# A bidirectional encoder block on one core: transposed scores in its second kind of heads

## The chip, the core and the metric

The kernel runs on one core of a Trainium2 chip. The metric is the device time of one execution in microseconds (us). The engines are TensorE (PE: matmuls, and transposes as matmuls with an identity; PEld: its weight loads), VectorE (DVE), ScalarE (ACT), GpSimd (POOL) and SyncE (SP), which issues most transfers. Each engine runs its own program in order and meets the others through semaphores. A matmul multiplies a stationary matrix (keys or values here) with columns that move past it and adds into PSUM; "128*128 128x384" in a row means a stationary 128 by 128 matrix and 384 moving columns.

## The reference, cut to what matters

```python
# two groups (prompt, sample) of 1024 tokens, each with 16 meta tokens in front: 1040 rows of 1024
hn = rmsnorm(h, attn_norm);  proj = hn @ w_in        # q_g k_g v_g c_q c_kv k_r gates
# first kind of heads: 8 query heads of 64 over 2 key heads (grouped)
# second kind, 8 heads: queries and keys of 64 + 32 turned = 96, values of 64, from latents c_q, c_kv
s = (qn . kn + qr . kr) * 96 ** -0.5                 # every query against all 1040 keys of its group
p = softmax(s)                                       # over the keys
o_m = p @ v_m
mixed = sigmoid(g_a) * (o_g @ w_o_gqa) + sigmoid(g_b) * (o_m @ w_o_mla)
h = h + mixed @ w_out
h = h + expert_choice_ffn(rmsnorm(h))                # 16 experts, each takes the 128 tokens it scores highest
y = rmsnorm(h, final_norm)[16:]
```

Everything is float32. A matmul reads rounded words (fp32r), so the kernel splits an operand into a rounded part (hi) and the remainder (lo) and adds the products hi by hi, hi by lo and lo by hi.

## The kernel before, in words

The program is a sequence of stages: projections (0 to 340 us of the profiled execution), latents (340 to 460), attention of the first kind of heads (460 to 870), of the second kind (870 to 1420), the mix of both with the gates and the output projection (1420 to 1981), residual and router (1981 to 2222), experts (2222 to 2992). Both kinds of heads are one function, `attention` (L1157), whose five engine programs run over all units: 4 units of the first kind, (group, key head) with four query heads each, and 16 of the second, (head, group). Nothing separates the kinds: the first block of the second is interleaved with the last of the first.

A unit of the second kind has 9 chunks of queries, eight of 128 and one of 16; three chunks make a block, so three blocks a unit and 48 in all. The scores of a chunk have the queries on the partitions and 1024 keys along the row: three split passes of two halves of 512 (L1388), and for the 16 meta keys products of their own (L1405, L1407). VectorE takes the maximum of each row (L1576), GpSimd makes a bias of it (L1655), ScalarE takes the exponential with that bias and its sum (L1492). The value product needs the keys on the partitions, so TensorE transposes the probabilities, eight 128 by 128 tiles a chunk (L1418); ScalarE copies them out of PSUM rounded (L1522), and VectorE subtracts that from PSUM for the remainder (L1601). Then come the value products of the block before: per key tile one with hi (L1445) and one with lo (L1446) against values whose hi and lo lie side by side in 128 columns, and one for the meta keys (L1442). The sums of exponentials are inverted (L1589) and spread over 64 rows by three transposes (L1454). ScalarE copies the low half of the result (L1536) and these scales (L1538), VectorE adds the halves (L1610), GpSimd scales and splits the sum (L1687, L1696, L1701), and SyncE stores it in `o_t` (L1319).

Order of issue is written out by hand. On TensorE a block interleaves, per chunk, the scores of the next chunk, the transposes of this one and a third of the value products of the block before. Queries, keys and values are double-buffered by unit (`Units`, L162): SyncE loads unit u+1 when unit u begins, 14 transfers for queries and keys, then 3 for the values, between its stores. In the last unit SyncE also loads the mix's first tokens (L260) from `o_t` once their stores have landed, and behind them its first two weight pieces (L264, L267); the mix splits those (L1860, L1913) ahead of its first matmul (L1840).

## Time and profile before

| | us |
|---|---|
| median of 3 runs | 2995.32 |
| lowest and highest run | 2992.8, 2998.2 |
| profiled execution, its own time (the span of the trace) | 2992.6 |

The profile's page gives each engine's busy time, then the same in 40 slices of 74.8 us, in tenths:

```profile
PE   8999899999999999999999999999965999999994
DVE  6777767888887777676334334433345555555555
ACT  4333336888887777677223223321222445544443
POOL 0000013444443333334000000000013233332331
PEclk9999898999999999999999999999976999999997
```

The attention of the second kind lies in slices 12 to 19. PEclk is the granted clock of TensorE in tenths of full speed. The busy time of VectorE and ScalarE in this stage is above that of the stages behind it, where TensorE is about as busy. The profiled execution has no other time of its own than this span.

### The profile page before, as it was taken

The page shows a single profiled execution, that of the slowest core. Times are in us where ns is not written, and L with a number is a line of the kernel's source. Part 1 is how long each engine was busy: PE and PEld are TensorE (multiplying, and loading weights), DVE is VectorE, ACT ScalarE, POOL GpSimd, SP SyncE. Part 2 cuts the span into 40 slices and gives each one's busy share as a digit, 9 for nine tenths or more (in the row PEclk, how much of TensorE's full clock was granted, in tenths as well). Part 3 has the DMA queues.
Part 4 walks back from the last instruction along what each step waited for, and adds up shares of the span by engine and source line. Part 5 has one row for each costly group of instructions (what it writes and reads, how often), then busy time and mean ns, then how long its engine had stood idle before and what let it go on. Part 6 is the DMA issues. An engine that isn't in the chain of part 4 may idle for free. (4 is left out here: it accounts for less than half of the span.)

```text
span 2992.6 us, 56058 instructions
## 1 busy us (share of the span) xinstructions
PE 2826.5 (94%) x20084; PEld 2619.8 (88%) x20084; DVE 1820.7 (61%) x3158; ACT 1479.4 (49%) x2701; POOL 684.4 (23%) x1247
## 2 busy tenths in 40 slices
PE   8999899999999999999999999999965999999994
PEld 7888698999998888887999999988844999999994
DVE  6777767888887777676334334433345555555555
ACT  4333336888887777677223223321222445544443
POOL 0000013444443333334000000000013233332331
PEclk9999898999999999999999999999976999999997
DMA  6556592202113224443757564456655898889977
GB/s 212 158 157 191 152 377 86 71 24 72 50 33 93 75 74 108 102 125 99 225 137 228 160 203 132 144 174 197 190 138 141 198 207 199 201 203 209 207 161 260
DMA packets 529044, 461.87 MB, mean 154 GB/s; under 512 B 53458, under 2 KB 464802, under 8 KB 528880
## 3 DMA queue, kind: packets, MB, share of 16 engines
q1 hardware_dynamic: 510256, 411.74, 48.0%
q0 software_dynamic: 16256, 47.89, 7.5%
q8 instruction: 90, 1.47, 0.2%
q14 instruction: 74, 0.61, 0.1%
q10 hardware_dynamic: 2368, 0.16, 0.0%
HBM read 315.57 MB, written 144.14 MB: 154 GB/s over the span
## 5 line engine op out<-in xcount | busy, mean ns | idle before, releaser
L1576 DVE TENSOR_REDUCE t_peak<-t_s_ps 128x1 f32<-128x1024 f32 (+2 forms) x276 | 336.8, 1221 | 84.8 <-PE t_s_ps L1388 83.9
L1388 PE MATMUL t_s_ps<-t_k,t_q 96*128 96x512 f32 (+2 forms) x1392 | 379.0, 402 | 4.8 <-ACT t_probs L1492 4.8
L1840 PE MATMUL c_acc<-c_tokens,c_w_hi 128*128 128x260 f32 x2048 | 373.0, 283 | 4.5 <-DVE c_w_lo L1913 4.5
L1601 DVE TENSOR_TENSOR t_pt_lo<-t_tp,t_pt_hi 128x512 fp32r<-128x512 f32 x552 | 336.4, 650 | 36.1 <-ACT t_pt_hi L1522 35.5
L1522 ACT CAST t_pt_hi<-t_tp 128x512 fp32r<-128x512 f32 x552 | 284.7, 565 | 113.0 <-PE t_tp L1418 112.0
L1840 PEld LDWEIGHTS c_acc<-c_tokens,c_w_hi 128*128 128x128 f32 x2048 | 316.8, 189 | 4.8 <-issue 4.8
L1492 ACT ACTIVATE t_probs<-t_s_ps,t_bias 128x1024 f32<-128x1024 f32 (+2 forms) x276 | 308.2, 1117 | 22.8 <-POOL t_bias L1655 8.1
L2445 PE MATMUL e_gu<-e_x_hi,w_hi 128*128 128x260 f32 x1024 | 293.7, 287 | 0.9 <-DVE e_x_lo L2650 0.9
L2445 PE MATMUL e_gu<-e_x_lo,w_hi 128*128 128x260 f32 x1024 | 289.9, 283 | 0.0
L1840 PE MATMUL c_acc<-c_tokens,c_w_lo 128*128 128x260 f32 x1024 | 289.8, 283 | 0.0
L2445 PE MATMUL e_gu<-e_x_hi,w_lo 128*128 128x260 f32 x1024 | 289.6, 283 | 0.0
L1388 PEld LDWEIGHTS t_s_ps<-t_k,t_q 96*128 96x128 f32 (+2 forms) x1392 | 244.0, 183 | 50.9 <-issue 5.5
L1418 PE MATMUL t_tp<-ident,t_probs 128*128 128x128 f32 (+2 forms) x2208 | 285.7, 271 | 0.5 <-DVE t_pt_lo L1601 0.5
L1913 DVE TENSOR_TENSOR c_w_lo<-c_raw,c_w_hi 128x1536 fp32r<-128x1536 f32 x64 | 112.8, 1762 | 277.9 <-ACT c_w_hi L1860 277.9
L1418 PEld LDWEIGHTS t_tp<-ident,t_probs 128*128 128x128 f32 (+2 forms) x2208 | 245.0, 141 | 30.4 <-ACT t_probs L1492 5.8
L2645 DVE TENSOR_TENSOR w_lo<-w_raw,w_hi 128x2048 fp32r<-128x2048 f32 x90 | 206.3, 2293 | 100.4 <-ACT w_hi L2546 99.7
L1445 PE MATMUL t_o_ps<-t_pt_hi,t_v 128*128 128x384 f32 (+2 forms) x736 | 261.5, 360 | 0.9 <-DVE t_summed L1610 0.9
L1446 PE MATMUL t_o_ps<-t_pt_lo,t_v 128*128 128x384 f32 (+2 forms) x736 | 237.1, 327 | 0.0
L1860 ACT CAST c_w_hi<-c_raw 128x1536 fp32r<-128x1536 f32 x64 | 94.8, 1481 | 259.2 <-DMA c_raw<-in_w_o_gqa 222.5
L1655 POOL TENSOR_SCALAR t_bias<-t_peak,t_meta_max 128x1 f32<-128x1 f32 (+2 forms) x276 | 79.5, 288 | 541.9 <-DVE t_peak L1576 541.9
L2445 PEld LDWEIGHTS e_gu<-e_x_hi,w_hi 128*128 128x128 f32 x1024 | 193.6, 189 | 1.1 <-DVE e_x_lo L2650 1.1
L2445 PEld LDWEIGHTS e_gu<-e_x_lo,w_hi 128*128 128x128 f32 x1024 | 193.9, 189 | 0.0
(299 smaller groups left out, 6569.2 us busy)
## 6 DMA issues: line engine op xcount, KB each, us to landing
c_raw<-in_w_in SPq DMA_DIRECT2D x64, 512.0 KB, 5.6
w_raw<-in_w_gate SPq DMA_DIRECT2D x64, 512.0 KB, 6.9
w_raw<-in_w_up SPq DMA_DIRECT2D x64, 512.0 KB, 9.3
w_raw<-in_w_down SPq DMA_DIRECT2D x64, 512.0 KB, 4.5
c_tokens<-o_t SPq DMA_DIRECT2D x32, 520.0 KB, 6.7
c_tokens<-hn_t SPq DMA_DIRECT2D x16, 1040.0 KB, 9.3
r_mt<-mix_t SPq DMA_DIRECT2D x32, 512.0 KB, 5.2
mix_t<-c_out_hi SPq DMA_DIRECT2D x32, 260.0 KB, 2.1
```

The lines of the kernel that those rows point to most:

```text
L1388: ins = pe.matmul(s_ps[0:r, n % 2, half * 512:(half + 1) * 512], query(n, a), key(n, c, half * 512, (half + 1) * 512), start=(at == 0), st ...
L1418: ins = pe.transpose(tp[:, f % RING, t * P:t * P + r], probs[0:r, n % 2, at:at + P], ident[0:r, 0:r])
L1445: pe.matmul(o_ps[:, 0:w], v[:, p, kk, :], pt_hi[:, b % 2, kk, 0:w], start=(kk == 0), stop=False)
L1446: pe.matmul(o_ps[:, 0:w], v[:, p, kk, :], pt_lo[:, b % 2, kk, 0:w], start=False, stop=False)
L1492: act.activation(probs[0:r, n % 2, :], s_ps[0:r, n % 2, :], ACT.Exp, bias=bias[0:r, b % 2, i:i + 1], accum_out=mp[0:r, b % 2, i, META:META ...
L1522: act.copy(pt_hi[:, b % 2, half * 4:half * 4 + 4, column(n):column(n) + r], tp[:, f % RING, :].rearrange("p (t n) -> p t n", t=4)[:, :, 0: ...
L1576: dve.tensor_reduce(peak[0:r, b % 2, i:i + 1], s_ps[0:r, n % 2, :], AX_X, ALU.max).then_inc(peak_done, 1)
L1601: dve.tensor_tensor(pt_lo[span], tp[:, f % RING, :].rearrange("p (t n) -> p t n", t=4)[:, :, 0:r], pt_hi[span].bitcast(F32), ALU.subtract) ...
L1840: pe.matmul(acc[:, b, mixer, 0:W], w[:, parity, mixer, k, :], tokens[t % 2][:, part, k, cols], start=(k == 0 and at == 0), stop=(k == DK - ...
L1913: dve.tensor_tensor(w_lo[:, parity, mixer, :, :], raw[:, mixer, :, :], w_hi[:, parity, mixer, :, :].bitcast(F32), ALU.subtract).then_inc(p ...
L2445: ins = pe.matmul(gu[:, j % 2, a, 0:W], w[:, j, at:at + P], t[:, k, :], start=(k == 0 and q == 0), stop=(k == DK - 1 and q == 2))
L2645: dve.tensor_tensor(w_lo[:, j, :], raw[:, j % RAW, :], w_hi[:, j, :].bitcast(F32), ALU.subtract)\
```

## The change: what it does

`attention` becomes `grouped_attention`, which holds the first kind alone and hands its last steps on as closures (`rest`), and a new `latent_attention` for the second kind, whose programs run these closures between their own first steps. A unit has three blocks of 348, 348 and 344 queries and nine key tiles, eight of 128 keys and one of 80 rows that holds the 16 meta keys three times, at rows 0, 32 and 64. The scores of a tile come out with the keys on the partitions and the block's queries along the row, so nothing has to be transposed for the value product. The maxima are found beforehand by nine further products per block, hi by hi, with the queries on the partitions: 116 queries against 348, 348 or 344 keys. VectorE reduces each; three transposes turn a block's maxima into one row, ScalarE copies that row into row 96 of the queries, where row 96 of the keys is -1, and the third score pass contracts 97 rows. ScalarE takes plain exponentials into SBUF, copies them rounded, and VectorE subtracts, SBUF from SBUF. The values have a column of ones at 128, so row 64 of the result holds the sum of the exponentials; the value product has three passes a tile with 65, 65 and 64 stationary columns, and one for the meta tile. ScalarE evacuates a block. Once per unit a chain on GpSimd moves the row of sums to 65 rows of 16, has VectorE invert it, sends it through device memory to 64 rows, multiplies, rounds, subtracts and stores; SyncE then only loads, 16 transfers a unit for queries and keys and 4 for values. The semaphores by which SyncE and GpSimd order later stages are shared now, and the stage's waits are handed to the mix.

```diff
-        self.k = ctx.enter_context(nc.sbuf_tensor("t_k", [P, 2, 2, TOK], F32R))
-        self.v = ctx.enter_context(nc.sbuf_tensor("t_v", [P, 2, XCH + 1, 2 * VD], F32R))
+        self.k = ctx.enter_context(nc.sbuf_tensor("t_k", [P, 2, 2, KEYS], F32R))
+        self.v = ctx.enter_context(nc.sbuf_tensor("t_v", [P, 2, XCH + 1, 2 * VD + 2], F32R))
...
+                sp.dma_start(k[NOPE:QK_M, p, part, 0:SEQ].bitcast(F32), scr["kr_t"][part, g, :, 0:SEQ]).then_inc(loaded, 16)
+                sp.dma_start(meta[NOPE:QK_M, :, :], spread(scr["kr_t"][part, g, :, SEQ:TOK], 1, M_COPIES)).then_inc(loaded, 16)
...
+        if mla:
+            sp.dma_start(self.v[2 * M_AT:M_ROWS, p, XCH, VD:2 * VD].bitcast(F32), values[g, SEQ:TOK, h, 0:VD])\
+                .then_inc(self.v_loaded[p], 16)
...
+            for at in (SEQ + M_AT, SEQ + 2 * M_AT):
+                pool.wait_ge(ready, done)
+                pool.memset(self.k[QK_M:QK_M + 1, p, 0, at:at + META].bitcast(F32), -1.0).then_inc(ready, 1)
...
-            for part in PARTS:
-                values(BLOCKS - 1, part)
-            scale_rows(BLOCKS - 1)
+
+            def finish():
+                for part in PARTS:
+                    values(BLOCKS - 1, part)
+                scale_rows(BLOCKS - 1)
+            rest["tensor"] = finish
...
+def latent_attention(nc, io, scr, block, held, ident, grouped, pads_ready, mix_loads):
...
+    AHEAD, LAG = 12, 3
+    MAXES, RING, EXPS = 3, 6, 4
...
+            for n in range(N_UNITS):
+                u = GQA_UNITS + n
+                if u + 1 < len(UNITS):
+                    if n == 0:
+                        for done, value in grouped["scored"]:
+                            sp.wait_ge(done, value)
+                    else:
+                        sp.wait_ge(st_filled, TILES * BLOCKS * n)
+                    held.load_qk(sp, scr, u + 1)
...
+            sp.wait_ge(stored, 32 * (N_UNITS - 1))
+            for nb in range(mix_loads.NB):
+                mix_loads.load_tokens(sp, scr, mix_loads.first, 0, nb, 2)
+            sp.wait_ge(st_filled, TILES * BLOCKS * (N_UNITS - 1))
+            for mixer in range(2):
+                mix_loads.load_piece(sp, io, 0, mixer)
...
+            def maxima(n):
+
+                b, piece = n // 9, n % 9
+                c, j = piece // 3, piece % 3
+                p, third, _, _ = place_of(b)
+                at, r = chunk(b, c)
+                if piece == 0 and third == 0:
+                    u = GQA_UNITS + b // BLOCKS
+                    pe.wait_ge(held.qk_loaded[u % 2], held.qk_after[u])
+                if n == 0:
+                    pe.wait_ge(*grouped["exponentials"])
+                if n >= MAXES:
+                    pe.wait_ge(max_done, n - MAXES + 1)
+                pe.matmul(max_ps[0:r, n % MAXES, 0:WIDTHS[j]], q[p][0:QK_M, at:at + r],
+                          k[0:QK_M, p, 0, STARTS[j]:STARTS[j] + WIDTHS[j]], start=True, stop=True).then_inc(max_filled, 1)
+
+            def max_rows(b):
+
+                pe.wait_ge(peak_done, b + 1)
+                at_least(pe, row_done, b)
+                for c in range(3):
+                    _, r = chunk(b, c)
+                    ins = pe.transpose(row_ps[0:1, c * ROWS:c * ROWS + r], row_max[0:r, b % 2, c:c + 1], ident[0:r, 0:r])
+                ins.then_inc(row_filled, 1)
+            def scores(t):
+                b, kk = tile_of(t)
+                p, third, cols, w = place_of(b)
+                keys = slice(SEQ, SEQ + M_ROWS) if kk == XCH else slice(kk * P, (kk + 1) * P)
+                out = st_ps[0:keys.stop - keys.start, t % 2, 0:w]
+                if t >= 2:
+                    pe.wait_ge(exp_done, t - 1)
+                low = slice(TOK + cols.start, TOK + cols.stop)
+                pe.matmul(out, k[0:QK_M, p, 1, keys], q[p][0:QK_M, cols], start=True, stop=False)
+                pe.matmul(out, k[0:QK_M, p, 0, keys], q[p][0:QK_M, low], start=False, stop=False)
+                if kk == 0:
+                    pe.wait_ge(row_done, b + 1)
+                pe.matmul(out, k[0:QK_M + 1, p, 0, keys], q[p][0:QK_M + 1, cols], start=False, stop=True).then_inc(st_filled, 1)
...
+                pe.wait_ge(lo_done, t + 1)
+                if kk == XCH:
+                    pe.matmul(out, v[0:M_ROWS, p, kk, high], p_meta[:, b % 2, 0:w], start=False, stop=True)\
+                        .then_inc(multiplied, 1)
+                    return
+                at = ring_slot(t)
+                pe.matmul(out, v[:, p, kk, high], p_hi[:, at, 0:w], start=(kk == 0), stop=False)
+                pe.matmul(out, v[:, p, kk, high], p_lo[:, at, 0:w], start=False, stop=False)
+                pe.matmul(out[0:VD], v[:, p, kk, 0:VD], p_hi[:, at, 0:w], start=False, stop=False).then_inc(multiplied, 1)
+
+            for n in range(9):
+                maxima(n)
+            grouped["rest"]["tensor"]()
+            for n in range(9, AHEAD):
+                maxima(n)
+            max_rows(0)
+            pe.wait_ge(*ones_ready)
+            for done, value in grouped["banks"]:
+                pe.wait_ge(done, value)
+            for t in range(NT + LAG):
+                if t < NT:
+                    b, kk = tile_of(t)
+                    scores(t)
+                    if t + AHEAD < NT:
+                        maxima(t + AHEAD)
+                    if kk == TILES - 2 and b + 1 < NB:
+                        max_rows(b + 1)
+                if t == LAG:
+                    pe.wait_ge(*grouped["summed"])
+                if t >= LAG:
+                    values(t - LAG)
...
+                act.activation(exps[0:r, t % EXPS, 0:w], st_ps[0:r, t % 2, 0:w], ACT.Exp).then_inc(exp_done, 1)
...
+                before = tile_before(t)
+                if before is not None:
+                    act.wait_ge(multiplied, before + 1)
+                act.copy(p_hi[:, ring_slot(t), 0:w], exps[:, t % EXPS, 0:w]).then_inc(hi_done, 1)
+
+            def max_row(b):
+                p, _, cols, w = place_of(b)
+                act.wait_ge(row_filled, b + 1)
+                act.copy(q[p][QK_M:QK_M + 1, cols], row_ps[0:1, 0:w]).then_inc(row_done, 1)
+
+            def evacuate(b):
+                p, third, cols, w = place_of(b)
+                act.wait_ge(multiplied, TILES * (b + 1))
+
+                if b == 0:
+                    act.wait_ge(*grouped["split"])
+                if third == 0 and b // BLOCKS >= 2:
+                    act.wait_ge(out_chain, LINKS * (b // BLOCKS - 2) + LOW)
+                act.copy(sums[:, p, cols], o_ps[0:VD + 1, b % 2, 0:w]).then_inc(evacuated, 1)
+
+            max_row(0)
+            grouped["rest"]["scalar"]()
+            for t in range(NT + 1):
+                if t < NT:
+                    exponential(t)
+                if t >= 1:
+                    hi(t - 1)
+                b, kk = tile_of(t)
+                if kk == LAG + 1 and b >= 1:
+                    evacuate(b - 1)
+                if kk == TILES - 1 and b + 1 < NB:
+                    max_row(b + 1)
+            evacuate(NB - 1)
...
+                dve.tensor_reduce(piece_max[0:r, b % 2, c, j:j + 1], max_ps[0:r, n % MAXES, 0:WIDTHS[j]], AX_X, ALU.max)\
+                    .then_inc(max_done, 1)
...
+                dve.tensor_tensor(p_lo[:, at, 0:w], exps[:, t % EXPS, 0:w], p_hi[:, at, 0:w].bitcast(F32), ALU.subtract)\
+                    .then_inc(lo_done, 1)
...
+            for n in range(9):
+                peaks(n)
+            grouped["rest"]["vector"]()
+            for n in range(9, AHEAD):
+                peaks(n)
+            for t in range(NT + 1):
+                if t + AHEAD < NT:
+                    peaks(t + AHEAD)
+                if t >= 1:
+                    lo(t - 1)
+                n, at = t // (BLOCKS * TILES), t % (BLOCKS * TILES)
+                if at == 10 and 1 <= n < N_UNITS:
+                    invert(n - 1)
+            invert(N_UNITS - 1)
+        @block.gpsimd
+        def _(pool):
+            for done, value in grouped["scored"]:
+                pool.wait_ge(done, value)
+            for p in range(2):
+                pool.memset(k[QK_M:QK_M + 1, p, 0, 0:TOK].bitcast(F32), -1.0).then_inc(ones_ready[0], 1)
+                pool.wait_ge(ones_ready[0], held.PREPARED + 1 + p)
+            for landed, value in grouped["stored"]:
+                pool.wait_ge(landed, value)
+            for n in range(N_UNITS):
+                _, g, h = UNITS[GQA_UNITS + n]
+                p = n % 2
+                pool.wait_ge(evacuated, BLOCKS * (n + 1))
+                pool.dma_start(total[:, :], sums[VD:VD + 1, p, :].rearrange("o (a c) -> o a c", c=16)).then_inc(relayed, 16)
+                pool.wait_ge(inverse_done, n + 1)
+                pool.dma_start(scr["inverse_t"][n, :].rearrange("(a c) -> a c", c=16), inverse[:, :]).then_inc(relayed, 16)
+                pool.wait_ge(relayed, RELAYS * n + INVERSE)
+                pool.dma_start(factor[:, :], spread(scr["inverse_t"][n, :], 0, VD)).then_inc(relayed, 16)
+                pool.wait_ge(relayed, RELAYS * n + FACTOR)
+                pool.tensor_tensor(sums[0:VD, p, :], sums[0:VD, p, :], factor[:, :], ALU.mult).then_inc(out_chain, 1)
+                pool.wait_ge(out_chain, LINKS * n + SCALED)
+                at_least(pool, stored, 32 * n)
+                pool.tensor_copy(o_hi[:, :], sums[0:VD, p, :]).then_inc(out_chain, 1)
+                pool.wait_ge(out_chain, LINKS * n + HIGH)
+                pool.tensor_tensor(o_lo[:, :], sums[0:VD, p, :], o_hi[:, :].bitcast(F32), ALU.subtract).then_inc(out_chain, 1)
+                pool.wait_ge(out_chain, LINKS * n + LOW)
+                for part, tile in enumerate((o_hi, o_lo)):
+                    pool.dma_start(scr["o_t"][1, part, g, h * VD:(h + 1) * VD, :], tile[:, :].bitcast(F32)).then_inc(stored, 16)
+            pool.wait_ge(stored, 32 * N_UNITS)
...
             load_pieces(0, 1)
+            sp.wait_ge(*attended["stored"])
...
-                    if t == 0 and isinstance(m, int) and m == 0 and b == 1:
-                        pe.wait_ge(*attended["summed"])
-                        pe.wait_ge(*attended["scaled_rows"])
+                    if t == 0 and isinstance(m, int) and m == 0:
+                        for done, value in attended["front_banks" if b == 0 else "back_banks"]:
+                            pe.wait_ge(done, value)
```

## Rows read from the trace of the kernel before

**Rows 1.** The page's first part: engine, busy us, share, instructions.

```profile
PE 2826.5 (94%) x20084; PEld 2619.8 (88%) x20084; DVE 1820.7 (61%) x3158; ACT 1479.4 (49%) x2701; POOL 684.4 (23%) x1247
```

**Rows 2.** Stretches table: stretch, length, busy PE, PEld, DVE, ACT, POOL, PEclk, DMA, GB/s.

```profile
870.00:1420.00 550.00, 536.72 (x3477) 464.97 (x3475) 391.66 (x687) 398.43 (x867) 208.67 (x558) 0.99 0.36 95
```

**Rows 3.** Waits of PE in 870 to 1420: us in total, times, longest.

```profile
PE t_tp L1405 <- DMA t_k<-kr_t: 7.5, 7, 5.6
```

**Rows 4.** Timeline of PE: start us, duration us, instruction, count, [idle before <- releaser].

```profile
870.14 0.18 PE L1405 MATMUL t_tp<-t_k,t_q 96*128 96x32 f32 x1
...
1393.85 0.18 PE L1405 MATMUL t_tp<-t_k,t_q 96*128 96x32 f32 x1
...
1420.28 0.48 PE L1840 MATMUL c_acc<-c_tokens,c_w_hi 128*128 128x260 f32 x2 [4.47 <-DVE c_w_lo L1913]
```

**Rows 5.** Timeline of PE at value products and scale transposes.

```profile
1064.93 0.34 PE L1446 MATMUL t_o_ps<-t_pt_lo,t_v 128*128 128x384 f32 x1
...
1065.11 0.34 PE L1445 MATMUL t_o_ps<-t_pt_hi,t_v 128*128 128x384 f32 x1
...
1065.97 0.49 PE L1454 MATMUL t_tp<-ident,t_inverse 128*64 128x128 f32 x3
...
1083.28 0.29 PE L1446 MATMUL t_o_ps<-t_pt_lo,t_v 128*128 128x272 f32 x1
...
1083.40 0.29 PE L1445 MATMUL t_o_ps<-t_pt_hi,t_v 128*128 128x272 f32 x1
```

**Rows 6.** Groups of ACT (busy us, mean ns | idle before), then its timeline.

```profile
L1866 ACT ACTIVATE c_gate<-c_acc 128x520 f32<-128x520 f32 x64 | 38.5, 601 | 23.5 <-PE c_acc L1847 23.4
...
L1873 ACT CAST c_out_hi<-c_mixed 128x260 fp32r<-128x260 f32 x64 | 26.2, 410 | 114.8 <-DVE c_mixed L1922 114.8
...
L2559 ACT ACTIVATE e_silu<-e_gu 128x260 f32<-128x260 f32 x64 | 24.7, 386 | 200.8 <-PE e_gu L2445 200.8
...
1101.63 1.07 ACT L1522 CAST t_pt_hi<-t_tp 128x512 fp32r<-128x512 f32 x2 [0.33 <-PE t_tp L1418]
```

**Rows 7.** Timeline of DVE and PE around one wait for the summed halves.

```profile
1412.48 0.55 DVE L1610 TENSOR_TENSOR t_summed<-t_o_ps,t_low_half 64x384 f32<-64x384 f32 x1 [1.90 <-ACT t_low_half L1536]
...
1413.09 0.40 PE L1445 MATMUL t_o_ps<-t_pt_hi,t_v 128*128 128x272 f32 x1 [0.89 <-DVE t_summed L1610]
...
1413.32 0.29 PE L1446 MATMUL t_o_ps<-t_pt_lo,t_v 128*128 128x272 f32 x1
```

**Rows 8.** Groups of DVE by line and form.

```profile
L1924 DVE TENSOR_TENSOR c_out_lo<-c_mixed,c_out_hi 128x260 fp32r<-128x260 f32 x64 | 27.5, 430 | 31.7 <-ACT c_out_hi L1873 31.7
...
L708 DVE TENSOR_REDUCE a_mean<-a_square 128x10 f32<-128x640 f32 x16 | 13.1, 820 | 27.5 <-ACT a_unused_latent L622 27.5
```

**Rows 9.** Timelines of POOL and DVE in the projections.

```profile
61.89 0.29 POOL L797 CAST a_v_st<-a_proj 128x128 fp32r<-128x128 f32 x1 [26.67 <-DMA gv<-a_v_st]
...
62.26 0.92 POOL L799 TENSOR_TENSOR a_v_st<-a_proj,a_v_st 128x128 fp32r<-128x128 f32 x1
...
62.89 0.63 DVE L735 TENSOR_TENSOR a_turn_sin<-a_normed,a_table 128x320 f32<-128x320 f32 x1
...
118.01 0.49 DVE L735 TENSOR_TENSOR a_turn_sin<-a_normed,a_table 128x320 f32<-128x320 f32 x1 [0.22 <-DVE a_normed L728]
...
118.05 0.60 POOL L797 CAST a_v_st<-a_proj 128x128 fp32r<-128x128 f32 x1 [18.85 <-DMA gv<-a_v_st]
```

**Rows 10.** Groups of POOL by line and form.

```profile
L1687 POOL TENSOR_TENSOR t_summed<-t_summed,t_scales 64x384 f32<-64x384 f32 x72 | 72.3, 1004 | 2.7 <-DVE t_summed L1610 2.7
...
L1696 POOL CAST t_out_hi<-t_summed 64x384 fp32r<-64x384 f32 x72 | 35.9, 498 | 0.1
...
L1687 POOL TENSOR_TENSOR t_summed<-t_summed,t_scales 64x272 f32<-64x272 f32 x16 | 12.2, 764 | 0.7 <-DVE t_summed L1610 0.7
```

**Rows 11.** DMA issues (KB each, median us to landing), and timeline of SP's queue.

```profile
mrot_meta<-l_r_hi POOLq DMA_DIRECT2D x1, 16.0 KB, 1.9
...
1405.83 2.19 SPq L260 DMA_DIRECT2D c_tokens<-o_t  x4
```

More of the change, by code:

```diff
@@ L387, in split_product, with project @@
     return ins
-def project(nc, io, scr, block, ident, early, ahead):
+def project(nc, io, scr, block, ident, early, ahead, passed):
     N = STEPS
     STAGED = 4
+    sp_passed, pool_passed = passed
     with ExitStack() as ctx:
@@ L807, in project, with latents @@
                 inputs_stored=[(hn_stored[0], 32 * ((N + 1) // 2 + 1)), (hn_stored[1], 32 * (N // 2))])
-def latents(nc, io, scr, block, ident, early, ahead, projected, first_units, pads_ready):
+def latents(nc, io, scr, block, ident, early, ahead, projected, first_units, pads_ready, passed):
     N = GROUPS * DOUBLES + 1
@@ L1141, in _ @@
             pool.wait_ge(*projected["multiplied"])
-            for p in range(2):
-                pool.memset(first_units.v[:, p, XCH, :].bitcast(F32), 0.0).then_inc(pads_ready, 1)
+            first_units.prepare(pool, pads_ready)
             for s in range(N):
@@ L1302, in load_qk @@
                     sp.wait_ge(tp_filled, number["meta_scores", first_block[u - 1] - 1] + 1)
-                if units[u][0] and not units[u - 1][0]:
-                    for done, value in latents_landed:
-                        sp.wait_ge(done, value)
                 held.load_qk(sp, scr, u)
@@ L1384, in scores @@
                     pe.wait_ge(exp_done, n - 1)
-                todo = passes(n)
-                for at, (a, c) in enumerate(todo):
+                for part in range(2):
                     for half in range(2):
-                        ins = pe.matmul(s_ps[0:r, n % 2, half * 512:(half + 1) * 512], query(n, a),
-                                        key(n, c, half * 512, (half + 1) * 512),
-                                        start=(at == 0), stop=(at == len(todo) - 1))
+                        ins = pe.matmul(s_ps[0:r, n % 2, half * 512:(half + 1) * 512], query(n),
+                                        key(n, part, half * 512, (half + 1) * 512), start=(part == 0), stop=(part == 1))
                 ins.then_inc(s_filled, 1)
@@ L1400, in meta_scores @@
                     n = b * PER + i
-                    u = chunks[n][0]
-                    mla = units[u][0]
-                    both = k[0:QK_M if mla else P, u % 2, :, SEQ:TOK]
+                    both = k[:, chunks[n][0] % 2, :, SEQ:TOK]
                     out = tp[0:rows(n), f % RING, i * 2 * META:(i + 1) * 2 * META]
-                    ins = pe.matmul(out.rearrange("p (a m) -> p a m", a=2), query(n, 0), both, start=True, stop=not mla)
-                    if mla:
-                        ins = pe.matmul(out[:, 0:META], query(n, 1), key(n, 0, SEQ, TOK), start=False, stop=True)
+                    ins = pe.matmul(out.rearrange("p (a m) -> p a m", a=2), query(n), both, start=True, stop=True)
                 ins.then_inc(tp_filled, 1)
@@ L1726, in _ @@
                 split_lo(b)
-    return dict(summed=(o_summed, BLOCKS), scaled_rows=(tp_act, number["scales", BLOCKS - 1] + 1), split=(out_done, BLOCKS),
-                stored=[(stored[p], store_total[p]) for p in range(2)])
-def mix(nc, io, scr, block, loads, attended, w_out, residual_loads):
+    return dict(rest=rest, scored=[(s_filled, N), (tp_filled, number["meta_scores", BLOCKS - 1] + 1)], exponentials=(exp_done, N),
+                banks=[(tp_lo, x_until[-1]), (tp_act, number["scales", BLOCKS - 1] + 1)], multiplied=(o_filled, BLOCKS),
+                summed=(o_summed, BLOCKS), split=(out_done, BLOCKS), stored=[(stored[p], store_total[p]) for p in range(2)])
@@ L1735, in mix @@
+def mix(nc, io, scr, block, loads, attended, w_out, residual_loads, passed):
     WIDE, NB, W, OK, HALF_K = loads.WIDE, loads.NB, loads.W, loads.OK, loads.HALF_K
+    sp_passed = passed[0]
     with ExitStack() as ctx:
@@ L1875, in _ @@
             split_pieces(0, 0, 0)
-            for landed, value in attended["stored"]:
-                act.wait_ge(landed, value)
             for t in range(PASSES):
@@ L1927, in _ @@
             split_pieces(0, 0, 0)
-            dve.wait_ge(*attended["split"])
-            for landed, value in attended["stored"]:
-                dve.wait_ge(landed, value)
             for t in range(PASSES):
@@ L2861, in build @@
         ahead = LatentLoads(nc, early)
-        projected = project(nc, io, scr, block, ident, early, ahead)
+        passed = nc.alloc_semaphore("sp_passed"), nc.alloc_semaphore("pool_passed")
+        projected = project(nc, io, scr, block, ident, early, ahead, passed)
         late = Region(nc, ctx, "late", G_Q)
```

277 lines of the change are left out of this document (202 added, 75 removed).

## The prediction, made before the changed kernel was run

> **What bounds the kernel now.** Start with the busy line: TensorE is busy 94% of the span, VectorE 61%, ScalarE 49% [rows 1]. The second kind of heads lies between 870 and 1420 us; the table of stretches for it shows TensorE busy for 536.7 of 550 us at a granted clock of 0.99 (the 2.4 GHz level), VectorE for 391.7, ScalarE for 398.4, GpSimd for 208.7 [rows 2]. So TensorE's instruction stream sets the pace, and the list of its waits holds 7.5 us for one key load (one hole of 5.6 us) and under 2 us for everything else [rows 3]. The timeline gives the marks: the stage's first meta scores start at 870.14, those of its 48th block at 1393.85, and the first matmul of the mix at 1420.28 [rows 4]. That is 523.7 us for 47 blocks, 11.1 us each, and 550.1 us for the whole stage. Against this 550.1 I set the changed stage; the work after the mix's first matmul, the projections and the first kind of heads are the same in both.
>
> **The change part by part: TensorE.** A block now covers 348, 348 or 344 queries. Per block it issues 27 score matmuls (9 key tiles by 3 passes), 9 maxima matmuls and 25 value matmuls, 61 in all, each with 344 or 348 moving columns; 72 transposes, 18 meta products, 9 meta transposes and 9 scale transposes per unit go. No matmul of this width is in the trace. Neighbours start 0.12 us apart at 272 columns and 0.175 us apart at 384 [rows 5]; a block would be 7.3 us by the one and 10.7 us by the other. 348 lies near the upper row; a line between them gives 0.158, and I take 61 x 0.158 = 9.64 us. New are three transposes that turn a column of maxima into a row. The nearest are the three that spread the sums, which end 0.49 us after they begin [rows 5]; the next instruction need not wait for all of that, and I take 0.33.
>
> **What waits at the edge of a block.** The third score pass of a block's first tile waits for the row of maxima, which ScalarE copies into the 97th query row. In its program that copy stands behind the exponential of the last tile and the hi copy of the tile before it. Exponential at 348: between 386 ns (260 columns) and 601 ns (520), so 459. Copy from SBUF: 410 ns at 260 grows to 483. The row copy, from PSUM like the exponential, 0.45. Each may start 0.1 us before its forerunner ends, as two copies of 590 ns do that take 1.07 us together [rows 6]. The last tile's scores are ready 0.68 us after its first matmul starts (two intervals, a matmul's own 0.33 and a hop); then 0.68 + 0.36 + 0.38 + 0.45 puts the row at 1.87. TensorE sees it after a hop of 0.06 and loses another 0.11 to the weight load that can't run ahead: a matmul that waited for VectorE's end at 1413.03 starts at 1413.09, its follower 0.23 later instead of 0.12 [rows 7]. So 2.03 against the 1.42 at which the matmul's turn would come: 0.61 us lost in each of 47 blocks. It could be nothing (if ScalarE gets there early) or 0.9 (if nothing overlaps). A block is then 9.64 + 0.33 + 0.61 = 10.58 us and a unit of three 31.7, against 33.4 before.
>
> **VectorE and ScalarE within a tile.** A full tile gives TensorE 7 matmuls, 1.106 us. VectorE reduces 348 scores (820 ns at 640 columns, so 515) and subtracts at 348 (430 at 260, so 521) [rows 8]: 1.04 us, or 0.87 started 0.09 early each. ScalarE needs 0.74. Neither should set the pace. The remainder that value matmul t needs is ready 2.08 us into tile t+1 and used 2.84 us into it: less a hop, 0.7 us of slack.
>
> **A port that two engines share.** The remainder was taken from PSUM and SBUF; now both operands, the exponentials and their rounded part, lie in SBUF. In the projections such instructions meet GpSimd's, and the one that comes second waits: a cast that takes 0.29 us alone takes 0.60, behind VectorE's instruction that ends at 118.50; a VectorE instruction of 0.49 us takes 0.63 when GpSimd's subtraction is under way [rows 9]. In the old stage GpSimd's scaling met none of these. In the new one it runs three long ones per unit beside 27 subtractions. Its product is 1004 ns at 384 columns and 764 at 272, 2.14 ns a column, so 2.41 us at 1040, the subtraction the same; the cast, 498 ns at 384, about 1.04 (1.35 in proportion) [rows 10]. The gap between two VectorE subtractions is 0.59 us, so the product starts in or before one and holds the next up for about 1.84 us, of which 0.7 is slack: 1.14 lost. The cast starts as soon as that subtraction ends and costs 0.3, the last subtraction 1.7. That is 3.1 us for a chain, and 14 chains run before the last unit starts: 43 us. Below it is nothing, if GpSimd lets go as soon as VectorE asks: the waits of VectorE that the rows show are only 0.14 us, and the slack hides those. Above it is 5.9 us a chain, with no slack left.
> The Trainium skill, "SBUF — State Buffer", section "Who interferes with whom", says that a VectorE instruction with two SBUF inputs contends with a GpSimd instruction that reads SBUF, and that the second fully blocks until the first has finished. It speaks against this change. By that rule the 3.1 us stand, by the 0.14 us alone they are nothing; no long GpSimd instruction meets such a subtraction in this trace, so the whole length is not shown.
>
> **Handover in front.** From 870.14 the first kind of heads has 8.6 us of TensorE's work left (34 value products 0.175 us apart, the rest transposes), formerly interleaved with the next unit's. Now nine maxima come next, of which six wait for reduces of 0.43 us each that begin only after the last but one block's halves are summed (878.7): 881.5. Values of the last block, three maxima, the row: 885.1. Then TensorE waits for two evacuations, the sum, GpSimd's scaling and its split, and two memsets of a single row with 1040 words, which it clears only after that split; by the GpSimd rows [rows 10] the first scores start at about 891.1. So 21 us, of which 12 are waits; 2.5 us more for the filling and for a clock that will have fallen. Without any wait it would be 12 us, and I give it up to 26.
>
> **Handover behind.** The mix's first tokens wait for the store of the last unit but one. Its chain on GpSimd starts in the last unit: the sums out 6.9 us into it; transfers of 2.1 us (1.9 from issue to landing) [rows 11]; VectorE's reciprocal in its place at tile 10, 14.6; to DRAM and back 19.6; product, cast and subtraction with waits 26.2; stored 29.9. Before, the mix's first matmul came 14.45 us after these token loads were issued (1405.83) [rows 11], on weights queued behind them. So 44.4 us from the last unit's start. Per-unit loads (16 transfers where there were 14) have 17 us before the first maxima need them and should be hidden. The last unit's own chain runs under the mix, whose second round of loads needs it 30 us later.
>
> **Sum.** 21 + 2.5 + 15 x 31.74 + 43.4 + 44.4 = 587.4 us against 550.1: 37 us longer. The profiled span is 2992.6 us; the median of the runs is 2995.3, 2.7 above it, which I add unchanged: 3032 us. A measurement of this kernel tells about 0.2% (6 us) from no change.
>
> **Rivals.** (A) GpSimd's instructions don't hold VectorE beyond its 0.7 us slack, and the 43.4 us vanish: 2989, not slower. For it: the only waits of VectorE in the trace are 0.14 us. Against: GpSimd's own wait ends with the other's end. The point that decides is a delay of 0.7 us. (B) The row of maxima comes in time, because hi copies and the row copy overlap more than I think: 47 x 0.61 = 29 us less, 3003. For it: ScalarE idles a quarter of each tile; against: program order puts two instructions in front. (C) VectorE sets the pace: waiting instructions don't overlap, so 0.515 + 0.521 and two hops of 0.06 make 1.16 us a tile against 1.106, 0.054 x 432 = 23 us more: 3055. Against: the sum is only just above, and VectorE's busy time in the stage is 71% now.
>
> **How the numbers follow.** Forecast 0.41, A 0.34, B 0.13, C 0.12. The forecast's own width is some 20 us to either side (0.005 us of a matmul's interval is 15 us, the row's transposes 7), A's and B's 15, and A with B's gain on top would be 2960. A is faster by over 0.2% in six of ten cases and within it in a quarter; B in a sixth and a quarter; the forecast hardly ever. That gives faster 0.22, within 0.13, slower 0.65. The range goes from inside A, 2970, to just above C, 3062; the forecast's own is 3010 to 3055.
>
> **What would show it.** In the stage: matmuls of 348 columns 0.158 us apart; blocks of 10.6 us where GpSimd computes nothing; before the third score pass of each first tile a wait of 0.6 us for the row's copy (B: none). VectorE subtractions of 0.52 us that take 1.5 to 2.4 us three times a unit, and value matmuls waiting for them (A: all alike). TensorE idle for 6 us before the first scores and about 10 us before the mix. If TensorE's waits are spread over all tiles and VectorE is busy over 95%, it was C. If matmuls are more than 0.17 us apart or a unit's keys arrive late, the sum is wrong in its first term.

## The result, and the profile after

The changed kernel takes 3038.57 us (median of 4 runs, 3037.04 to 3045.08) against 2995.66 us in the runs beside it: a ratio of 1.015, 95% interval 1.0132 to 1.0168. The forecast was 3032, with 2970 to 3062. The profiled span is 3036.0 us, 43.4 more. The page's first part and the table of stretches for the changed stage answer to [rows 1, 2]:

```profile
PE 2811.9 (93%) x19748; PEld 2615.8 (86%) x19748; DVE 1915.6 (63%) x3430; ACT 1481.9 (49%) x2813; POOL 628.7 (21%) x847
```

```profile
872.00:1463.00 591.00, 522.93 (x3140) 462.26 (x3139) 485.18 (x959) 401.40 (x979) 147.65 (x141) 0.97 0.39 95
```

TensorE has less to do, 522.9 us where it had 536.7, in a stage of 591 us where it was 550: it waits. For how long and for whom is in the list of its waits, 870 to 1480 us (us in total, times, longest), which answers to [rows 3]:

```profile
PE n_o_ps L1893 <- DVE n_p_lo L2002: 23.1, 23, 1.9
PE n_st_ps L1876 <- ACT t_q L1947: 20.1, 47, 0.6
PE c_acc L2168 <- DVE c_w_lo L2239: 11.5, 1, 11.5
PE n_st_ps L1872 <- POOL t_k L2029: 6.0, 1, 6.0
PE n_o_ps L1889 <- DVE n_p_meta L1998: 5.3, 5, 1.3
```

Each line is a step of the forecast: VectorE's held-up subtractions (first and fifth), the row of maxima, the mix's weights, the fills before the first scores. The edge of a block in TensorE's timeline: two passes 0.16 apart, then the third behind ScalarE's copy:

```profile
1169.37 0.32 PE L1872 MATMUL n_st_ps<-t_q,t_k 96*128 96x348 f32 x1
1169.53 0.32 PE L1873 MATMUL n_st_ps<-t_q,t_k 96*128 96x348 f32 x1
1170.28 0.43 PE L1876 MATMUL n_st_ps<-t_q,t_k 97*128 97x348 f32 x1 [0.43 <-ACT t_q L1947]
...
1181.01 0.42 PE L1876 MATMUL n_st_ps<-t_q,t_k 97*128 97x348 f32 x1 [0.43 <-ACT t_q L1947]
```

From one such edge to the next is a block, 10.73 us. Where GpSimd computes, the timelines of GpSimd and VectorE show the two taking turns (this is one of the longest chains):

```profile
1189.81 2.40 POOL L2043 TENSOR_TENSOR n_sums<-n_sums,n_factor 64x1040 f32<-64x1040 f32 x1 [2.88 <-DMA n_factor<-inverse_t]
1192.28 1.22 POOL L2046 CAST n_o_hi<-n_sums 64x1040 fp32r<-64x1040 f32 x1
1193.58 2.60 POOL L2048 TENSOR_TENSOR n_o_lo<-n_sums,n_o_hi 64x1040 fp32r<-64x1040 f32 x1
```

```profile
1189.86 2.73 DVE L2002 TENSOR_TENSOR n_p_lo<-n_exps,n_p_hi 128x348 fp32r<-128x348 f32 x1 [0.18 <-ACT n_p_hi L1942]
1192.51 0.50 DVE L1983 TENSOR_REDUCE t_piece_max<-n_max_ps 116x1 f32<-116x344 f32 x1
1192.94 0.94 DVE L2002 TENSOR_TENSOR n_p_lo<-n_exps,n_p_hi 128x348 fp32r<-128x348 f32 x1
1193.80 0.51 DVE L1983 TENSOR_REDUCE t_piece_max<-n_max_ps 116x1 f32<-116x348 f32 x1
1194.34 2.21 DVE L1998 TENSOR_TENSOR n_p_meta<-n_exps,n_p_meta 16x348 fp32r<-16x348 f32 x1
```

A subtraction that takes 0.52 us alone takes 2.73, 0.94 and 2.21 beside the product, the rounding and the subtraction of GpSimd; the reductions between them, which read PSUM, keep their 0.5. Each of the three ends 0.37 to 0.38 us after GpSimd's instruction does, and so do all 42 held-up subtractions of the 14 chains that run before the last unit.

### The profile page after: what moved, and what is told of

Same layout as the page of the kernel before. It is cut to its first block and busy times, and to the rows that moved or that the text cites. A ratio compares the mean times of both kernels' runs of the same rounds, so it can differ in the third digit from the quotient of the medians.

```text
span 3036.0 us, 55157 instructions
## 1 busy us (share of the span) xinstructions
PE 2811.9 (93%) x19748; PEld 2615.8 (86%) x19748; DVE 1915.6 (63%) x3430; ACT 1481.9 (49%) x2813; POOL 628.7 (21%) x847
## 5 line engine op out<-in xcount | busy, mean ns | idle before, releaser
L2168 PE MATMUL c_acc<-c_tokens,c_w_hi 128*128 128x260 f32 x2048 | 373.3, 284 | 13.1 <-DVE c_w_lo L2239 11.5
L1929 ACT ACTIVATE n_exps<-n_st_ps 128x348 f32<-128x348 f32 (+3 forms) x432 | 198.8, 460 | 167.5 <-PE n_st_ps L1876 165.3
L2002 DVE TENSOR_TENSOR n_p_lo<-n_exps,n_p_hi 128x348 fp32r<-128x348 f32 (+1 forms) x384 | 240.4, 626 | 38.0 <-ACT n_p_hi L1942 28.7
L1983 DVE TENSOR_REDUCE t_piece_max<-n_max_ps 116x1 f32<-116x348 f32 (+3 forms) x432 | 219.9, 511 | 41.3 <-PE n_max_ps L1852 39.7
L2188 ACT CAST c_w_hi<-c_raw 128x1536 fp32r<-128x1536 f32 x64 | 94.8, 1480 | 264.9 <-DMA c_raw<-in_w_o_gqa 228.4
L2168 PEld LDWEIGHTS c_acc<-c_tokens,c_w_lo 128*128 128x128 f32 x1024 | 193.7, 189 | 0.0
L2769 PEld LDWEIGHTS e_gu<-e_x_hi,w_lo 128*128 128x128 f32 x1024 | 193.4, 189 | 0.0
L2175 PE MATMUL c_acc<-c_tokens,c_w_hi 128*128 128x260 f32 x1024 | 187.2, 283 | 0.0
L1942 ACT CAST n_p_hi<-n_exps 128x348 fp32r<-128x348 f32 (+1 forms) x384 | 181.3, 472 | 0.0
L2870 ACT CAST w_hi<-w_raw 128x2048 fp32r<-128x2048 f32 x90 | 171.2, 1902 | 8.9 <-PE e_dn L2794 7.5
L1576 DVE TENSOR_REDUCE t_peak<-t_s_ps 128x1 f32<-128x1024 f32 x132 | 160.6, 1217 | 19.7 <-PE t_s_ps L1390 19.4
L1601 DVE TENSOR_TENSOR t_pt_lo<-t_tp,t_pt_hi 128x512 fp32r<-128x512 f32 (+1 forms) x264 | 166.5, 670 | 2.3 <-ACT t_pt_hi L1522 2.0
```

What stands on the lines that cost most here:

```text
L1576: dve.tensor_reduce(peak[0:r, b % 2, i:i + 1], s_ps[0:r, n % 2, :], AX_X, ALU.max).then_inc(peak_done, 1)
L1601: dve.tensor_tensor(pt_lo[span], tp[:, f % RING, :].rearrange("p (t n) -> p t n", t=4)[:, :, 0:r], pt_hi[span].bitcast(F32), ALU.subtract) ...
L1929: act.activation(exps[0:r, t % EXPS, 0:w], st_ps[0:r, t % 2, 0:w], ACT.Exp).then_inc(exp_done, 1)
L1942: act.copy(p_hi[:, ring_slot(t), 0:w], exps[:, t % EXPS, 0:w]).then_inc(hi_done, 1)
L1983: dve.tensor_reduce(piece_max[0:r, b % 2, c, j:j + 1], max_ps[0:r, n % MAXES, 0:WIDTHS[j]], AX_X, ALU.max)\
L2002: dve.tensor_tensor(p_lo[:, at, 0:w], exps[:, t % EXPS, 0:w], p_hi[:, at, 0:w].bitcast(F32), ALU.subtract)\
```

## The experiments

**GpSimd's instructions cut to 16 columns.** The product becomes as below, the rounding and the subtraction likewise; two fills clear their output tiles once, ahead of the first unit.

```diff
+            for tile in (o_hi, o_lo):
+                pool.memset(tile[:, :].bitcast(F32), 0.0).then_inc(cleared, 1)
...
-                pool.tensor_tensor(sums[0:VD, p, :], sums[0:VD, p, :], factor[:, :], ALU.mult).then_inc(out_chain, 1)
+                pool.tensor_tensor(sums[0:VD, p, 0:16], sums[0:VD, p, 0:16], factor[:, 0:16], ALU.mult).then_inc(out_chain, 1)
```

> The three GpSimd instructions of a unit's chain (product, rounding, subtraction) take 16 of their 1040 columns; the scaling of the other columns is left out, the transfers and waits of the chain stay. Theory (GpSimd's long instructions hold up VectorE's subtractions): every third block, 13.4 us on average now, falls to the 10.74 us of the others, 14 times 2.7 = 38 us: 3038 goes to 3000, and no subtraction of VectorE takes over 0.6 us. Rival (the third block of a unit is long because of its loads, its chain's transfers or the unit's edge): third blocks stay at 12.5 to 14.7 us and the time stays at 3038.

2991.34 us (0.9988, 0.9979 to 0.9998). The 44 blocks from the second row copy to that of the last unit's first block (904.85 to 1375.74 us) take 470.9 us; in the changed kernel 510.2 (906.83 to 1417.02). ScalarE's row copies, first here, then in the changed kernel:

```profile
904.85 0.44 ACT L1947 CAST t_q<-n_row_ps 1x348 fp32r<-1x348 f32 x1
...
1375.74 0.44 ACT L1947 CAST t_q<-n_row_ps 1x348 fp32r<-1x348 f32 x1
```

```profile
906.83 0.44 ACT L1947 CAST t_q<-n_row_ps 1x348 fp32r<-1x348 f32 x1
...
1417.02 0.44 ACT L1947 CAST t_q<-n_row_ps 1x348 fp32r<-1x348 f32 x1
```

That is 39.3 us, 2.81 for each of 14 chains; the longest subtraction is 576 ns. The time fell by 9 more than expected. Of these, 5.2 are the last chains, which became shorter too: from the last unit's row copy to the mix 40.8 us, not 46.0. With these instructions short, third blocks take 10.6 to 10.7 us: nothing else makes them long.

**The same work in pieces.**

```diff
-                pool.tensor_tensor(sums[0:VD, p, :], sums[0:VD, p, :], factor[:, :], ALU.mult).then_inc(out_chain, 1)
+                cuts = [slice(at, at + 130) for at in range(0, TOK, 130)]
+                for cut in cuts:
+                    ins = pool.tensor_tensor(sums[0:VD, p, cut], sums[0:VD, p, cut], factor[:, cut], ALU.mult)
+                ins.then_inc(out_chain, 1)
...
```

> The same arithmetic, but each of GpSimd's three long instructions is cut into 8 of 130 columns, about 0.33 us each. Theory that the hold lasts for one instruction: a subtraction of VectorE waits at most about 0.35 us, less than the 0.7 us of slack, so the third blocks fall to about 10.8 us and the time to 3000 to 3005. Rival (GpSimd keeps VectorE out for as long as it has work queued, or both slow each other by total overlap): third blocks stay above 12.5 us and the time at 3030 to 3040.

3005.75 us (1.0033, 1.002 to 1.0045). The same 44 blocks take 470.9 us: the whole price is gone, with the longest subtraction at 0.85 us, so VectorE gets in between two pieces. One product on GpSimd, and VectorE's subtractions beside it:

```profile
1205.98 4.34 POOL L2045 TENSOR_TENSOR n_sums<-n_sums,n_factor 64x130 f32<-64x130 f32 x8 [2.97 <-DMA n_factor<-inverse_t]
```

```profile
1207.37 0.66 DVE L2002 TENSOR_TENSOR n_p_lo<-n_exps,n_p_hi 128x348 fp32r<-128x348 f32 x1 [0.19 <-ACT n_p_hi L1942]
...
1209.17 0.83 DVE L1998 TENSOR_TENSOR n_p_meta<-n_exps,n_p_meta 16x348 fp32r<-16x348 f32 x1 [0.17 <-ACT n_p_meta L1937]
```

GpSimd pays instead; its eight products are 4.34 us from first to last where one was 2.40, and the longer chain holds up the mix (its first matmul waits 20.6 us, not 11.5).

**GpSimd only writes.** The product becomes a fill as below, the rounding a fill of `o_hi`, the subtraction a second fill of `o_lo`.

```diff
-                pool.tensor_tensor(sums[0:VD, p, :], sums[0:VD, p, :], factor[:, :], ALU.mult).then_inc(out_chain, 1)
+                pool.memset(o_lo[:, :].bitcast(mybir.dt.bfloat16), 1.0).then_inc(out_chain, 1)
...
```

> The three GpSimd instructions are replaced by fills of the output tiles, which only write SBUF: two of 2080 half words and one of 1040 words per partition, about 1.9, 1.0 and 1.9 us if a fill takes 0.92 ns a column as the two row fills at 893 us do; the scaling and the split are left out. Theory that only GpSimd's reads of SBUF hold VectorE's second input: no subtraction over 0.6 us, third blocks at 10.74, time at 3000. Rival (any GpSimd instruction of that length holds it): subtractions of 1.2 to 2 us, third blocks at 12 us, time at about 3018.

2994.84 us (1.0, 0.9991 to 1.001); 470.9 us for the 44 blocks. GpSimd and VectorE in this kernel's timeline:

```profile
1203.83 1.82 POOL L2043 MEMSET n_o_lo<- 64x2080 bf16 x1 [2.85 <-DMA n_factor<-inverse_t]
1205.72 0.96 POOL L2046 MEMSET n_o_hi<- 64x1040 f32 x1
```

```profile
1203.95 0.52 DVE L2002 TENSOR_TENSOR n_p_lo<-n_exps,n_p_hi 128x348 fp32r<-128x348 f32 x1 [0.17 <-ACT n_p_hi L1942]
1204.65 0.52 DVE L1983 TENSOR_REDUCE t_piece_max<-n_max_ps 116x1 f32<-116x344 f32 x1 [0.18 <-PE n_max_ps L1852]
1205.35 0.52 DVE L2002 TENSOR_TENSOR n_p_lo<-n_exps,n_p_hi 128x348 fp32r<-128x348 f32 x1 [0.18 <-ACT n_p_hi L1942]
```

A fill of 1.82 us holds nothing; the longest subtraction is 0.52 us. So what held VectorE up is GpSimd's reading of SBUF.

**The row copied one tile earlier.**

```diff
-                if kk == TILES - 1 and b + 1 < NB:
+                if kk == TILES - 2 and b + 1 < NB:
                     max_row(b + 1)
```

> ScalarE copies the row of maxima one tile earlier in its program (behind the hi copy of tile 6 of the block before, not of tile 7), nothing else. Theory (the third score pass of a block's first tile waits for the copy because of ScalarE's order): the 47 waits of 0.43 us go, with the weight load they hold back blocks of 10.74 fall to 10.15 to 10.3 us, and the time to 3011 to 3020. Rival (the transposes of the maxima come too late whatever ScalarE's order): ScalarE now stops for them before the exponential of the last tile, blocks stay at 10.7 or grow, time 3035 to 3045.

3020.43 us (1.0095, 1.0077 to 1.0113). The waits for the row are gone and blocks without a chain take 10.03 us on average of two, 0.70 less. That is 31 us over 44 blocks, of which 12 came back: a chain now costs 3.69 us ((492.1 - 44 x 10.01) / 14), not 2.81. The likely reason is that the wait at the edge had been time in which a late subtraction could catch up; some 3 of the 12 are the clock (last section).

**Fills first.** The fills of row 96 go from the new stage's GpSimd program to ahead of these lines:

```diff
+            pool.wait_ge(s_filled, N)
+            pool.wait_ge(tp_filled, number["meta_scores", BLOCKS - 1] + 1)
+            for p in range(2):
+                pool.memset(k[QK_M:QK_M + 1, p, 0, 0:TOK].bitcast(F32), -1.0).then_inc(held.ready, 1)
+                pool.wait_ge(held.ready, held.PREPARED + 1 + p)
             for b in (BLOCKS - 2, BLOCKS - 1):
                 scale(b)
```

> The two fills that write -1 into row 96 of the keys stand ahead of GpSimd's last two scalings of the first kind of heads, not behind them. Theory (in the front handover TensorE's last 6.0 us wait, before the first scores, is for these fills, which stood in line behind that scaling): the wait shrinks to about 1.4 us (then ScalarE's copy of the scales is last), first scores 4.6 us earlier, 3038 goes to 3034. Rival (something else is just behind, the store or the loads): under 1 us gained.

3040.45 us (1.0158, 1.0141 to 1.0176): no gain. The first scores did come earlier, 18.1 us after the first kind's last scores begin and not 24.1. But the second unit's keys, loaded behind the last stores, were now waited for, which they had not been before:

```profile
PE n_max_ps L1857 <- DMA t_k<-kr_t: 2.9, 1, 2.9
```

The granted clock in the 5.2 us behind that wait is 0.69, the block takes 15.4 us and not 10.74, and from the last scores to the mix it is 590.4 us against 592.0.

**Weights before tokens.**

```diff
+            sp.wait_ge(st_filled, TILES * BLOCKS * (N_UNITS - 1))
+            for mixer in range(2):
+                mix_loads.load_piece(sp, io, 0, mixer)
             sp.wait_ge(stored, 32 * (N_UNITS - 1))
...
-            sp.wait_ge(st_filled, TILES * BLOCKS * (N_UNITS - 1))
-            for mixer in range(2):
-                mix_loads.load_piece(sp, io, 0, mixer)
```

> In the last unit SyncE issues the mix's first two weight pieces before it waits for the store of the last unit but one, not behind the token loads that need that store. Theory (the last link of the handover behind is the weights' landing and splitting, queued behind the tokens: issued at 1450.5 us, split from 1459.6, first matmul 1463.0): the mix starts once the tokens have landed, at about 1455, 8 us earlier, 3038 goes to 3030. Rival (the tokens themselves land as late as the weights): 0 to 2 us.

3039.53 us (1.0156, 1.0138 to 1.0175): no gain either. The mix begins 584.6 us after the last scores, 7.4 earlier. Of these, 3.3 came from the chains before it, which the edit doesn't touch (44 blocks in 506.9 us); the edit itself gave 4.0, from the last unit's row copy to the mix 42.0 us and not 46.0. Then the mix stops in its third weight piece, for 7.1 us where the changed kernel stopped for 1.6:

```profile
1497.32 0.80 PE L2168 MATMUL c_acc<-c_tokens,c_w_hi 128*128 128x260 f32 x2 [7.10 <-DVE c_prod L2245]
```

In SyncE's queue that piece stands behind the wait for the last unit's stores, and this wait ends no earlier: the tokens behind it are issued at 1473.75, 62 us after the last unit's row copy (60 in the changed kernel), the weights at 1481.35. The last unit's chain meets the mix's weight splits, whose subtractions on VectorE take both operands from SBUF as well, and here GpSimd is the one held up: its rounding takes 2.46 us and its subtraction 3.86, where they took 1.06 and 2.47.

**All four.** 

> Pieces of 130 columns, the earlier row copy, the earlier fills and the earlier weights together. If the four causes are separate and the pieces hold at the shorter block: 3005.75 for the pieces alone, less 47 times 0.70 us (33) for the row, 4.6 for the fills and 10.5 for the weights (the tokens are issued at 1415.4 with pieces, and the mix began at 1431.5): about 2958, 1.2% under the kernel before. If the shorter blocks leave VectorE's subtractions less slack, so that even pieces delay them, third blocks stay 1 us longer: about 2973.

2972.38 us (0.9928, 0.9909 to 0.9948). No block takes over 10.1 us in the chains, so the pieces hold at the shorter block and the rival fails, though its number, 2973, came out. The mix stops for 12.6 us at the same place as in the experiment before, and that is most of the missing 14; the second unit's keys are waited for again, 2.5 us.

```profile
PE c_acc L2175 <- DVE c_prod L2252: 12.6, 1, 12.6
```

**Units by group.** On top of all four; SyncE's wait for the last stores moves to where the second group's tokens are loaded.

```diff
-[(1, g, h) for h in range(HEADS) for g in range(GROUPS)]
+[(1, g, h) for g in range(GROUPS) for h in range(HEADS)]
...
-            sp.wait_ge(stored, 32 * (N_UNITS - 1))
+            sp.wait_ge(stored, 32 * HEADS)
...
```

> As the one with all four, and the units of the second kind ordered by group and then head, so that the mix's first tokens need the stores of the eighth unit only; SyncE's wait for the last store moves to where the second group's tokens are loaded into memory that the sums held. If the wait for the last unit but one's chain is all that is left of the handover behind, the mix starts 3 to 4 us after TensorE's last value matmul (one weight piece split), about 6 us earlier than with all four: 2951. If the last unit's chain, now under the running mix, delays SyncE's weight loads, the gain is eaten up: 2958 or more.

2972.64 us (0.993, 0.9913 to 0.9947). Again SyncE's queue: twelve token transfers in one place put a later weight piece back, and TensorE waits 13.2 us for it. The mix's first matmul still waits 7.6 us, since VectorE's reciprocal of the last unit stands ahead of the split, and the second unit's keys cost 3.7.

**Four tiles behind.**

```diff
-    AHEAD, LAG = 12, 3
+    AHEAD, LAG = 12, 4
```

> One number changed: the value products follow four tiles behind the scores, not three, so the remainder that they need has 1.1 us more slack (1.8 us, not 0.7). Theory (what a held-up subtraction costs is its delay less the slack): delays of up to 2.2 us leave at most 0.4 us each, third blocks fall from 13.4 to about 11.2 us, 14 times 2.2 = 31 us less: 3038 goes to about 3008. Rival (the delay reaches TensorE by another way as well, through ScalarE's exponentials, which wait for the subtraction four tiles back, or through the maxima, whose reductions queue behind it): third blocks stay above 12.3 us, time above 3022.

3016.45 us (1.0075, 1.0057 to 1.0093), between the two. The 44 blocks take 487.6 us, 1.20 a chain, where 0.5 was expected and 2.81 was. Both ways named for the rival would show as waits of TensorE for exponentials or for maxima; there are none in the stage's list but the one of 0.8 us that was there before:

```profile
PE n_st_ps L1876 <- ACT t_q L1947: 19.9, 47, 0.6
PE n_o_ps L1893 <- DVE n_p_lo L2002: 13.0, 17, 1.6
...
PE n_max_ps L1852 <- DVE t_piece_max L1983: 0.8, 1, 0.8
```

So the price is not each delay less the slack, as the expectation had it: the delays add up. VectorE's two instructions of a tile start 0.43 us apart when they queue, 0.87 us in a tile of 1.106, so between two delays it catches up only some 0.24 us a tile. In the mean of the 14 chains the changed kernel's delays are 1.57, 0.31 and 1.65 us, 3.5 in sum (the chain shown above has 4.3); 3.75 with the early row, 3.3 here. From these an estimate: the sum, less the slack of the tile lag (0.7, or 1.8 here), less a wait of 0.7 at an edge where there is one, plus what the clock took (last section: 0.4, 0.6 and nothing a chain). That gives 2.5 for the changed kernel, 3.7 for the early row, 0.8 here, against 2.81, 3.69 and 1.20. This account is argued from these runs; none shows it by itself, and it leaves up to 0.4 us open. The price also varies with the same code in the chains: 2.92 (its one block with the late keys set aside) and 2.58 in the experiments with early fills and with early weights, which had 4 and 2 of the clock's drops.

**All of it, mended.** In words, on top of the one with units by group: pieces, early row, early fills, early weights, units by group, tokens two transfers a time, the last reciprocal behind the first split, the second unit's keys ahead of the last stores.

> As the one with units ordered by group, and three waits that showed there mended: the tokens of the mix's second pass are loaded two at a time between the weights (TensorE waited 13.2 us for a late piece behind twelve of them), the last unit's reciprocal stands behind the first weight split on VectorE (the mix waited 7.6 us, of which 6 for the transfer that the reciprocal needs), and the second unit's keys are loaded ahead of the first kind's last stores (3.7 us). If nothing else is just behind, 2972 goes to 2951; if the last unit's chain or SyncE's queue holds up the mix again, 2960 to 2968.

2947.91 us (0.9847, 0.9829 to 0.9865): 1.5% under the kernel before, 3% under the changed one. Its waits of TensorE in 868 to 1480 us:

```profile
PE c_acc L2180 <- DVE c_w_lo L2251: 3.8, 1, 3.8
PE n_st_ps L1879 <- ACT t_scales L1538: 1.5, 1, 1.5
PE c_acc L2180 <- DVE c_prod L2257: 1.2, 1, 1.2
PE n_max_ps L1859 <- DVE t_piece_max L1990: 0.8, 1, 0.8
```

## Why the prediction was right

**TensorE's own work: right.** Matmuls of 348 columns are 0.16 us apart, and blocks without the row's wait take 10.03 us, where 9.64 + 0.33 = 9.97 was summed.

**The edge of a block: right in kind, 0.1 too small.** The wait itself is 0.43 us, and the early row gives back 0.70 for it, where I said 0.61. Rival B (no wait) is out: it was there 47 times, 20.1 us in all.

**The port: right in its mechanism, close in size partly by luck.** Forecast 3.1 us a chain and 43 in all, measured 2.81 and 39.3. What the old trace could not show, that a hold lasts for GpSimd's whole instruction, the 42 subtractions show that end 0.37 to 0.38 us after GpSimd's; rival A (no hold) is out by the first three experiments. The Trainium skill ("SBUF — State Buffer", section "Who interferes with whom") also says that such a VectorE instruction does not contend with a GpSimd instruction that only writes; the 0.52 us beside a fill of 1.82 agree. The delays were 3.5 us a chain in the mean, where 1.84, 0.3 and 1.7 were counted. Two things were left out that work against each other: the wait at the edge is slack too (about 0.7 us, by the early row), and four of the chains lost some 1.4 us each to the clock (last section).

**VectorE as the pace (rival C): out.** With GpSimd's chain cut to 16 columns blocks take 10.7 us, VectorE is busy for 390.7 of the 470.9 us of the 44 blocks (83%; the sign of C was over 95%) and waits for others.

**Handover in front: 2 us short.** From the first kind's last scores to the second's first 24.1 us (871.00 to 895.06), forecast 22.0 on this mark, which was at 869.13 in the kernel before. Timelines of PE, before and after:

```profile
869.13 1.17 PE L1388 MATMUL t_s_ps<-t_k,t_q 128*64 128x512 f32 x4
```

```profile
871.00 1.17 PE L1390 MATMUL t_s_ps<-t_k,t_q 128*64 128x512 f32 x4
...
888.57 0.46 PE L1861 MATMUL n_row_ps<-ident,t_row_max 116*1 116x116 f32 x3
895.06 0.66 PE L1872 MATMUL n_st_ps<-t_q,t_k 96*128 96x348 f32 x1 [6.03 <-POOL t_k L2029]
```

The order of the waits was as foretold, the fills last, and their 6.0 us too. The 2 us lie ahead of the row's transposes, which end 18.0 us after the mark where 16.0 was forecast: the granted clock was 0.50 from 883.75 to 886.42 us (the 1.2 GHz level), and ten value products of the last block stood 0.27 us apart, not 0.15 as behind them. The forecast's 2.5 us for the filling and the clock are counted in the middle term below.

**Handover behind: 2 us short.** 46.4 us from the last unit's start (1416.60), forecast 44.4. GpSimd's chain in the last unit: the sums out at 1423.60, 7.0 us after that start, forecast 6.9; the product at 1437.27 (20.7, forecast 19.6); the tokens issued at 1448.40 (31.8, forecast 29.9). Then 14.6 us to the mix, as in [rows 11]:

```profile
1437.27 2.48 POOL L2043 TENSOR_TENSOR n_sums<-n_sums,n_factor 64x1040 f32<-64x1040 f32 x1 [3.12 <-DMA n_factor<-inverse_t]
```

```profile
1448.40 2.08 SPq L301 DMA_DIRECT2D c_tokens<-o_t  x4
```

**The sum.** 24.1 + 521.5 + 46.4 = 592.0 us between these marks, where the kernel before had 551.2 (869.13 to 1420.28): 40.9 us longer, forecast 37. The middle term meets its forecast of 522.0 partly by luck: its 45 blocks were 5.5 us longer than summed (10.70 us in the mean, not 10.58), the chains 4.1 shorter and the filling, by difference, 1.9. The remaining 2.5 us of the span lie before (1.9) and behind (0.7); the time before this mark differs by up to 2.3 us between runs with the same code there.

The range was wider than it had to be, since what decided between forecast and rival A could not be read from the old trace.

## What to carry to other kernels

Before an operand moves from PSUM to SBUF on VectorE, look for long GpSimd instructions that read SBUF in the same stretch, price each at up to its length, add the delays up if VectorE has little time to catch up (0.24 us a tile here), take the slack of whoever waits off the sum, and cut the GpSimd instruction into pieces shorter than that slack. A gain at the edge of a stage is real only when the queue behind it (here SyncE's, with a wait in front of the next weights) has been followed too: two mends that moved their waits by 6.0 and 4.0 us gained nothing alone.

## What the runs showed of the hardware that I had not expected

Some of the chains cost a drop of TensorE's clock. After a wait of 1.71 us and 1.65 us of work at the granted clock of 0.97, the changed kernel's matmuls stand 0.29 us apart for 3.19 us, at 0.50 (the 1.2 GHz level). The table of stretches, columns as in [rows 2], and two rows of PE's timeline:

```profile
1161.51:1163.16 1.65, 1.65 (x11) 1.54 (x11) 1.65 (x5) 0.47 (x2) 0.89 (x2) 0.97 0.50 108
1163.16:1166.35 3.19, 3.19 (x13) 2.95 (x13) 1.96 (x5) 1.61 (x5) 0.00 (x0) 0.50 0.41 111
```

```profile
1163.16 0.49 PE L1872 MATMUL n_st_ps<-t_q,t_k 96*128 96x344 f32 x1
1163.44 0.49 PE L1873 MATMUL n_st_ps<-t_q,t_k 96*128 96x344 f32 x1
```

In the 44 blocks this happened in 4 chains of the changed kernel and in 6 with the early row, where the longest waits are 1.74 and 1.76 us, in none with the lag of four, where it is 1.25, and in none of the first three experiments. Each cost some 1.4 us: 11 matmuls 0.29 us apart and not 0.16. That the waits cause it is argued from this count; not every one does, since seven waits of the changed kernel are over 1.7 us long.
